# A decoder layer on eight cores: another order of norms, projections and weight loads around the last attention

## The diff under test

- Row buffers: six (TKR) in turn in place of four (TK); t = 3 uses four others, in the memory of the attention's values (VAF). The rows of the next tile are loaded earlier, and the loads of a tile (dL) are spread over eight steps.
- The first LayerNorm's gain and bias are folded with the modulation into two vectors, MDX, which the eviction of dX applies. The transposes dX read the rows before gain and bias, in two halves of two blocks each; GpSimd applies gain and bias to the rows later, beside the gate chunks.
- Down weights: for t = 2 and 3 they are loaded once into the memory of the keys and values (WDK) after the attention and kept.
- The down projection starts after gate product 15 and waits for the last one at step 8; for t = 3 its groups go block by block.
- The second LayerNorm of a tile is placed among the down steps and the next tile's d steps. In the last tile VectorE applies gain and bias to one half of each row block.
- From 20 units before the last tile's attention on, 1.35 blocks per unit. The down projection of t = 2 starts only after the attention.

```diff
+RATE_FFN = 1.35
...
-STEP_W = {"fm": 1.0, "tm": 1.0, "hfm": 0.25, "hr": 1.0, "dT": 0.3, "dO": 1.0, "dX": 0.6, "eG": 1.0, "eU": 1.0, "fD": 0.5,
+STEP_W = {"fm": 1.0, "tm": 1.0, "hfm": 0.25, "hr": 1.0, "dT": 0.3, "dO": 1.0, "dX": 0.5, "eG": 1.0, "eU": 1.0, "fD": 0.5,
...
 def d_steps(t):
-    out = [("dL", t)]
     seq = [("dT", 0), ("dO", 0, 0), ("dO", 0, 1), ("dT", 1), ("dS", 0), ("dO", 1, 0), ("dO", 1, 1), ("dR", 0), ("dT", 2), ("dS", 1),
            ("dO", 2, 0), ("dN", 0), ("dO", 2, 1), ("dR", 1), ("dT", 3), ("dS", 2), ("dO", 3, 0), ("dN", 1), ("dO", 3, 1), ("dR", 2),
-           ("dS", 3), ("dN", 2), ("dR", 3), ("dN", 3)]
-    out += [(x[0], t) + x[1:] for x in seq]
-    out += [("dX", t, kc) for kc in range(8)]
-    return out
+           ("dS", 3), ("dX", 0, 0), ("dN", 2), ("dX", 0, 1), ("dR", 3), ("dX", 0, 2), ("dN", 3), ("dX", 0, 3)]
+    seq += [("dX", 1, kp) for kp in range(4)]
+    return [(x[0], t) + x[1:] for x in seq]
+
+
+def merged(ds, rest, k):
+
+    out, rest = [], list(rest)
+    for s in ds:
+        kind = {"dS": "fS", "dR": "fR", "dN": "fN"}.get(s[0])
+        while kind and any(r[0] == kind for r in rest):
+            out.append(rest.pop(0))
+        out.append(s)
+        out += rest[:k]
+        rest = rest[k:]
+    return out + rest
...
-               [[(j, hf) for j in range(4) for hf in range(2)]]) for t in range(4)}
+               [[(j, hf) for j in range(4) for hf in range(2)]] if t == 2 else
+               [[(j, 0), (j, 1)] for j in range(4)]) for t in range(4)}
...
     def f_groups(t):
+
         out = [[s] for s in e_steps(t)]
+        beside_c = {}
+        if t < 2:
+            beside_c = {(2, 0): ("fS", 0), (2, 1): ("fS", 1), (2, 2): ("fR", 0), (2, 3): ("fR", 1), (2, 4): ("fN", 0),
+                        (2, 6): ("fN", 1), (2, 10): ("fW", 0), (3, 3): ("fW", 1)}
+            rest = [("fS", 2), ("fS", 3), ("fR", 2), ("fR", 3), ("fN", 2), ("fW", 2), ("fN", 3), ("fW", 3)]
+        elif t == 2:
+            rest = [("fU", 0, 0), ("fS", 0), ("fU", 0, 1), ("fR", 0), ("fS", 1), ("fU", 0, 2), ("fN", 0), ("fW", 0), ("fR", 1),
+                    ("fS", 2), ("fU", 0, 3), ("fN", 1), ("fW", 1), ("fR", 2), ("fS", 3), ("fN", 2), ("fW", 2), ("fR", 3),
+                    ("fN", 3), ("fW", 3)]
+        else:
+            for j in range(3):
+                beside_c.update({(j + 1, 0): ("fS", j), (j + 1, 2): ("fR", j), (j + 1, 4): ("fN", j), (j + 1, 6): ("fW", j)})
+            rest = [("fS", 3), ("fR", 3), ("fN", 3), ("fW", 3)]
         for gi, grp in enumerate(FGROUPS[t]):
             for c in range(11):
                 out.append([("fD", t, gi, c)])
-            out.append([("fU", t, gi)])
-            done = [j for j in range(4) if all((j, hf) in sum(FGROUPS[t][:gi + 1], []) for hf in range(2))
-                    and any((j, hf) in grp for hf in range(2))]
-            for j in done:
-                out.append([("fS", t, j)])
-        for j in range(4):
-            out.append([("fR", t, j)])
-            out.append([("fN", t, j)])
-            out.append([("fW", t, j)])
-        return out
-
-    stream += f_groups(0)
-    for t in (1, 2, 3):
-        stream += [[s] for s in d_steps(t)]
+                if t < 2 and gi < 3 and c in (1, 4, 7, 10) and 4 * gi + (c - 1) // 3 < 8:
+                    out.append([("dL", t + 1, 4 * gi + (c - 1) // 3)])
+                if t == 2 and 1 <= c < 9:
+                    out.append([("dL", t + 1, c - 1)])
+                if (gi, c) in beside_c:
+                    x = beside_c[(gi, c)]
+                    out.append([(x[0], t) + x[1:]])
+            if t != 2:
+                for j in sorted({j for j, _ in grp}):
+                    out.append([("fU", t, gi, j)])
+        rest = [(x[0], t) + x[1:] for x in rest]
+        if t == 3:
+            return out + [[s] for s in rest]
+        if t == 2:
+            out += [[rest.pop(0)]]
+        return out + [[s] for s in merged(d_steps(t + 1), rest, 3 if t == 2 else 1)]
+
+    for t in range(4):
         stream += f_groups(t)
...
-    after_unit = {("dL", t): LAST_OF[4 * t + 3] + 4 for t in range(4)}
+    after_unit = {("dL", t, 4): LAST_OF[4 * t + 3] + 4 for t in range(4)}
+    after_unit[("fD", 2, 0, 0)] = 10 ** 9
     after_unit.update({("fm", t, "Q0", 0): U_FIRST[t - 1] for t in (2, 3)})
     i = 0
     n = 0
     while n <= NU + 3:
         pl.it(n)
-        acc += RATE
+        acc += RATE if n < U_FIRST[3] - 20 else RATE_FFN
...
+    WDK = [KTS[:, fc * D:(fc + 1) * D] if fc < 16 else VAS[:, (fc - 16) * D:(fc - 15) * D] for fc in range(NFC)]
+    TK3 = [VAF[:, 3072 + j * D:4096 + j * D] for j in range(4)]
+
+    def tk(t, j):
+
+        return TK3[j] if t == 3 else TKR[(4 * t + j) % NTK]
...
-        def dX(t, kc):
-            key = ("dX", t, kc)
-            e.wait_ge(sm["s_gb"], 2 * (8 * t + 4))
+        def dX(t, jj, kp):
+            key = ("dX", t, jj, kp)
+            e.wait_ge(sm["s_ap"], 2 * (8 * t + 2 * jj + 2))
             bank = bank_free(key)
-            for j in range(4):
-                i = e.transpose(out=bank[:, j * 128:(j + 1) * 128], in_=TK[j][:, kc * 128:(kc + 1) * 128], identity=IDF)
+            for k in range(2):
+                for j in range(2):
+                    c0, kc = k * 256 + j * 128, 2 * kp + k
+                    i = e.transpose(out=bank[:, c0:c0 + 128], in_=tk(t, 2 * jj + j)[:, kc * 128:(kc + 1) * 128],
+                                    identity=IDF)
             i.then_inc(full[B[key]], 1)
...
         def fD(t, gi, c):
             grp = FGROUPS[t][gi]
             keys = [("fd", t, gi, x) for x in range(len(grp))]
+            late = []
+            if t == 2:
+                last = [B[("eU", 2, NFC - 2)], B[("eU", 2, NFC - 1)]]
+                late = [x for x in range(len(grp)) if B[keys[x]] in last]
             if c == 0:
-                for key in keys:
-                    bank_free(key)
-                if gi == 0:
-                    last = ("eU", t, NFC - 1)
-                    e.wait_ge(free[B[last]], K[last] + 1)
-            for hf in group_hfs(grp):
-                w = WD_IX[(t, gi, c, hf)]
-                e.wait_ge(ring("ld_wd", w % NWD), 16 * (w // NWD + 1))
-            for f2 in range(2):
-                fc = 2 * c + f2
-                for x, (j, hf) in enumerate(grp):
+                for x, key in enumerate(keys):
+                    if x not in late:
+                        bank_free(key)
+            if gi == 0 and c in (0, 8):
+                done = ("eU", t, 15 if c == 0 else NFC - 1)
+                e.wait_ge(free[B[done]], K[done] + 1)
+            if t < 2:
+                for hf in group_hfs(grp):
                     w = WD_IX[(t, gi, c, hf)]
-                    i = mm(PB[B[keys[x]]][:, :], ACTT[:, fc, j * 128:(j + 1) * 128], WDR[w % NWD][:, f2, :], fc == 0,
-                           fc == NFC - 1)
-                    if fc == NFC - 1:
-                        i.then_inc(full[B[keys[x]]], 1)
-            if c < 10:
+                    e.wait_ge(ring("ld_wd", w % NWD), 16 * (w // NWD + 1))
+            elif t == 2:
+                e.wait_ge(ring("ld_wr", c), 32)
+
+            def chunk(cc, xs):
+                for f2 in range(2):
+                    fc = 2 * cc + f2
+                    for x in xs:
+                        j, hf = grp[x]
+                        if t < 2:
+                            w = WDR[WD_IX[(t, gi, cc, hf)] % NWD][:, f2, :]
+                        else:
+                            w = WDK[fc][:, hf * 512:(hf + 1) * 512]
+                        i = mm(PB[B[keys[x]]][:, :], ACTT[:, fc, j * 128:(j + 1) * 128], w, fc == 0, fc == NFC - 1)
+                        if fc == NFC - 1:
+                            i.then_inc(full[B[keys[x]]], 1)
+                return i
+
+            if late and c < 3:
+                chunk(c, [x for x in range(len(grp)) if x not in late])
+                return
+            if late and c == 3:
+                for x in late:
+                    bank_free(keys[x])
+                for cc in range(3):
+                    chunk(cc, late)
+            i = chunk(c, range(len(grp)))
+            if c < 10 and t < 2:
                 i.then_inc(sm["fdc"], 1)
...
+            if x >= 28:
+                r = r[:, 0:512]
+                e.wait_ge(sm["s_ap"], 2 * (x + 1))
+                vtt(r, r, LN2G[:, 0:512], ALU.mult).then_inc(sm["s_gd"], 1)
+                e.wait_ge(sm["s_gd"], 2 * j + 1)
+                vtt(r, r, LN2B[:, 0:512], ALU.add).then_inc(sm["s_gd"], 1)
...
+        def dX(t, jj, kp):
+            key = ("dX", t, jj, kp)
             bank = is_full(key)
-            if t == 0:
-                for c in (6, 7, 8, 9):
-                    own_done(("mg", c))
-            vts(H2T[:, kc, :], bank[:, :], MODP[:, 32 + kc:33 + kc], MODP[:, 24 + kc:25 + kc], ALU.mult,
-                ALU.add).then_inc(free[B[key]], 1)
+            for k in range(2):
+                kc = 2 * kp + k
```

(186 more changed lines are left out.)

40 lines of the change are left out of this document (13 added, 27 removed), and 2 rows, old and new, of the table sem_names.

## What the kernel has to compute

```python
def stick_breaking_attention(q, k, v):          # 8 heads x 64, blocks of 128 rows
    z = jnp.einsum('bhqd,bhkd->bhqk', qi, kf) * scale
    log_beta = jax.nn.log_sigmoid(z)
    log_one_minus = jnp.where(causal, jax.nn.log_sigmoid(-z), 0.0)
    tail = lax.cumsum(log_one_minus, axis=3, reverse=True) - log_one_minus
    w = jnp.where(causal, jnp.exp(log_beta + tail), 0.0)
    return jnp.einsum('bhqk,bhkd->bhqd', w, vf)
...
def conv_glu_ffn(h, w_ff_gate, w_ff_up, conv_w, conv_b, w_down):
    gate = h @ w_ff_gate
    up = h @ w_ff_up
    gp = jnp.pad(gate, ((0, 0), (CONV_WIDTH - 1, 0), (0, 0)))
    conv = sum(gp[:, i:i + S, :] * conv_w[i] for i in range(CONV_WIDTH)) + conv_b
    return (jax.nn.silu(conv) * up) @ w_down
...
        h = x * (1.0 + scale_a) + shift_a
        y = hybrid_mixer(h, ...)                 # attention and gated linear attention, then @ w_out
        x = layer_norm(DEEPNORM_ALPHA * x + (1.0 + gate_a) * y, ln1_g[l], ln1_b[l])
        h = x * (1.0 + scale_f) + shift_f
        y = conv_glu_ffn(h, w_ff_gate[l], w_ff_up[l], conv_w[l], conv_b[l], w_down[l])
        x = layer_norm(DEEPNORM_ALPHA * x + (1.0 + gate_f) * y, ln2_g[l], ln2_b[l])
```

## Baseline

| | |
|---|---|
| time, median of three runs | 2331.22 us (2323.14 to 2428.97) |
| profiled execution, its own time | 2333.58 us |
| its span, slowest core (core 2) | 2332.0 us |
| spans of the eight cores | 2298.9 to 2332.0 us |
| mean granted TensorE clock, core 2 | 0.834 |
| TensorE matmul busy | 1572.6 us, 67% |
| VectorE / ScalarE / GpSimd busy | 1160.0 / 1084.5 / 521.7 us |
| the last attention unit ends near | 1857 us |

### Profiler output for the unedited kernel

One profiled execution on the slowest core, in us unless ns is written; L12 is line 12 of the kernel. 1 busy time (PEld: TensorE's weight loads), 2 busy tenths in 40 slices (PEclk: granted clock), 3 DMA queues, 4 the chain that ended last, 5 costly groups with the idle time before them and its releaser, 6 DMA issues.

```text
span 2332.0 us, 34386 instructions; the slowest of 8 cores (2298.9 to 2332.0 us)
## 1 busy us (share of the span) xinstructions
PE 1572.6 (67%) x9640; PEld 747.0 (32%) x9640; DVE 1160.0 (50%) x2228; ACT 1084.5 (47%) x1557; POOL 521.7 (22%) x433
## 2 busy tenths in 40 slices
PE   1785677666866778556455887936888837853983
PEld 1342333233333333233222333313333313321431
DVE  4343454445554565333346676336565447733843
ACT  0351101445655558356436787835889602400420
POOL 1142411110331032100004222033111043224223
PEclk9896678778886899766678999968999968986996
DMA  9553436332552244100013664541222533323432
GB/s 279 132 103 110 107 90 147 85 67 62 132 142 49 54 109 116 62 20 3 28 40 82 117 127 95 153 153 35 69 73 75 158 134 111 106 92 137 128 108 72
DMA packets 125145, 231.19 MB, mean 99 GB/s; under 512 B 25299, under 2 KB 35332, under 8 KB 121894
## 3 DMA queue, kind: packets, MB, share of 16 engines
q1 hardware_dynamic: 105110, 187.72, 25.5%
q0 software_dynamic: 19280, 37.10, 10.8%
q10 hardware_dynamic: 576, 4.19, 0.5%
HBM read 233.91 MB, written 32.15 MB: 114 GB/s over the span
## 4 chain that ended last, share of the span: by engine, by line
PE 42%; DVE 18%; issue 13%; ACT 11%; DMA 8%; POOL 6%; DVEq 1%; POOLq 1%; SPq 1%; ACTq 0%
PE PP L787 30%; PE PP L791 8%; POOL ARENA L1942 5%; DVE ARENA L1416 4%; DVE ARENA L1413 4%; DVE ARENA L1410 3%; ACT ES L1215 3%; ACT ARENA L1215 3%; PE PP L862 3%; ACT SP L1215 2%; ACT WT L1215 2%; DVE OACC L1413 2%; DMA ARENA<-w_ada 2%; DMA KT<-w_ada 1%; DVE ARENA L1419 1%
## 5 line engine op out<-in xcount | busy, mean ns | idle before, releaser
L787 PE MATMUL PP<-ARENA 128*128 128x512 bf16 (+7 forms) x4352 | 988.1, 380 | 153.9 <-DVE ARENA L1413 36.1
L1942 POOL TENSOR_TENSOR ARENA<-ARENA 128x512 f32<-128x512 f32 (+3 forms) x247 | 387.6, 1574 | 1238.5 <-ACT ARENA L1215 475.3
L787 PEld LDWEIGHTS PP<-ARENA 128*128 128x128 bf16 (+3 forms) x4352 | 415.9, 103 | 691.0 <-issue 335.2
L1215 ACT ACTIVATE ES<-PP 128x1024 f32<-128x1024 f32 (+3 forms) x320 | 285.8, 893 | 381.6 <-PE PP L791 274.5
L1215 ACT ACTIVATE ARENA<-ARENA 128x512 f32<-128x512 f32 (+1 forms) x347 | 218.4, 629 | 280.6 <-DVE ARENA L1419 129.3
L1215 ACT ACTIVATE WT<-PP 128x1024 bf16<-128x1024 f32 (+3 forms) x320 | 285.7, 893 | 73.7 <-PE PP L791 71.8
L1215 ACT ACTIVATE SP<-ES 128x1024 bf16<-128x1024 f32 (+3 forms) x320 | 296.6, 927 | 0.3 <-issue 0.2
L791 PE MATMUL PP<-SP,CBF 128*128 128x512 bf16 (+2 forms) x960 | 267.7, 394 | 8.6 <-ACT SP L1215 8.4
L787 PE MATMUL PP<-QT,KT 64*128 64x512 bf16 (+3 forms) x640 | 129.8, 385 | 189.2 <-ACT WT L1215 180.9
L1419 DVE COPY ARENA<-PP 128x512 f32<-128x512 f32 (+5 forms) x137 | 77.9, 569 | 225.8 <-PE PP L787 130.6
L862 PE MATMUL PP<-VA,WT 128*128 128x65 bf16 x2176 | 132.8, 204 | 49.5 <-DVE OACC L1413 49.3
(11 more groups left out here) (105 smaller groups left out, 1211.2 us busy)
## 6 DMA issues: line engine op xcount, KB each, us to landing
ARENA<-wd_s SPq DMA_DIRECT2D x132, 256.0 KB, 3.0
ARENA<-wg_s SPq DMA_DIRECT2D x66, 256.0 KB, 2.7
ARENA<-wu_s SPq DMA_DIRECT2D x66, 256.0 KB, 2.7
ARENA<-w_ada SPq DMA_DIRECT2D x64, 256.0 KB, 3.1
ARENA<-wfm POOLq DMA_DIRECT2D x48, 256.0 KB, 5.4
ARENA<-wtm POOLq DMA_DIRECT2D x12, 1024.0 KB, 9.2
ARENA<-w_down SPq DMA_DIRECT2D x44, 256.0 KB, 3.5
KT<-xt SPq DMA_DIRECT2D x32, 256.0 KB, 4.1
```

Of the source, the lines that this page charges most:

```text
L787: return e.matmul(out, lhsT=lhsT, rhs=rhs, start=start, stop=stop)
L1215: return e.activation(out=out, in_=in_, func=func, bias=bias, scale=scale)
L1942: return e.tensor_tensor(out=out, in0=in0, in1=in1, op=op)
```

## On the chip

Faster: a run takes 7.1% less time than it did.

The kernel after takes 0.929 of the time of the kernel before (95% interval 0.922 to 0.937): 165 us less than 2331 us, by the ratio. The profiled execution took 2161.77 us. The forecast was 2200 us, between 2135 and 2265 us. Some executions of both kernels had one half of the chip at a lower granted clock (2274 us was one of the change's times); the ratio compares the others.

What follows compares the result with a forecast made beforehand. The prediction took TensorE's in-order queue, stopped by every wait for a row normalisation, as the limit in the last attention and after it. 2331 - 137 - 22 - 9 + 37 = 2200 us, between 2135 and 2265 us.

Steps and rivals of the forecast that it cites:

- the time lay in stops behind norms and loads: Last attention and after: TensorE's in-order queue stops at every wait for a row normalisation; 137 us and 22 us come back.
- 69 us before the first transposes of the last two row tiles: Behind the attention: of 78.9 us waiting for second LayerNorm, gain, bias and loads, only 10 us stay.
- the start of the down projection and the end of the span: Behind the attention: the 20.6 us before down projections vanish; of 38.8 us after the last matmul, 14 stay.
- What the stop consists of: Before a row tile's first transposes: previous tile's second LayerNorm, GpSimd gain and bias, and loads run alone; 78.9 us, two times.
- 22 us come back inside the attention: Inside the attention: the same kind of stop, 34 ES instructions in 100 us instead of 50, loses 32 us; 22 back.
- The 22 us that the forecast had for second transposes: Last two row tiles: of 32.3 us waiting for gain and bias before the second transposes, 10 us stay.
- the higher rate gives 9 us: Attention units: 40 blocks move from the tail, saving 69 us there and costing 60 us beside the attention; 9 us gained.
- 37 us would be lost to short evictions, gains beside the gate chain and unhidden norm steps: Estimated loss: twice as many short transpose evictions, GpSimd gains beside the gate chain, norm steps t = 3's projection cannot hide.
- 137 us of stops gone: Behind the attention: stops before first and second transposes, before the down projection and at the span's end shrink by 137 us.
- The way to slower: Between attention units: new GpSimd and norm steps lengthen 148 units by 1.3 us, tail saves only 100; about 2364 us, chance 0.02.

## Looking back

### Why the prediction was right

The main cause of the measured outcome: TensorE no longer stops for 27 to 42 us between row tiles. The kernel ran at 0.929 of the time before, 165 us less, while TensorE's busy time stayed (1572.6 and 1571.1 us). With the order between row tiles alone put back (second LayerNorm, stores, next loads, then projection) it took 0.970, so that order is worth 94 us, give or take 20. With the first LayerNorm's gain and bias back ahead of the transposes it took 0.941: 27 us, give or take 20. With the early start of the down projection and the block-by-block end undone it took 0.944: 33 us, give or take 18. Together 154 of 165 us.

**That the time lay in stops behind norms and loads: right.** The forecast summed what it expected to come back: 69 us before the first transposes of the last two row tiles plus 22 us for the same stop in the attention, 91 us; measured 94 us. In the rows the waits before the first transposes of the last two row tiles were 36.9 and 42.0 us. After, they are replaced by 15.4 us of waits inside the projection of the last one (such waits were some 5 us a row tile before). For the start of the down projection and the end of the span it had 45 us; measured 33 us.

**What the stop consists of: named loosely.** The forecast said that norm, gain and loads run alone. The chain shows an order of queues: the load of the attention's output (8 to 9 us) needs nothing of the norm, but was issued behind four stores that wait for some 20 us of GpSimd's gain and bias. In the change its own buffers and an earlier place in the plan let it go ahead. The run with the order put back kept all buffers and still had stops of 36.7 to 42.3 us, so with the buffers alone the stops stay; how much the earlier loads and how much the place of the norm steps give was not separated.

**That 22 us come back inside the attention: too low, the first size that missed.** With the old rate of 1.08 put back alone, the new kernel's attention ended with the same work done earlier than before: 47 us between the cores where it ended last, 41 us by the medians of the eight cores. The forecast counted only the stop of 27 us before one row tile's first transposes. The kernel before also stood still twice before second transposes in the attention, for GpSimd's gain and bias (1230 to 1850 us of core 2: total us, times, longest us):

```profile
PE PP L1031 <- POOL ARENA L1942: 28.6, 2, 14.3
PE PP L1011 <- DMA ARENA<-on_s: 27.1, 1, 27.1
```

The 22 us that the forecast had for second transposes are those of the last two row tiles alone; the 27 us measured for the folded gain and bias are of all four.

**That the higher rate gives 9 us: not seen, and both of its prices were too low.** The forecast let 40 blocks leave the part behind the attention for 69 us and cost 60 us in the attention. With 1.08 in place of 1.35 the new kernel took 0.929 as well. The part behind the attention was 87 us longer and the attention 88 us shorter. The work that moved was sized well: 336 matmuls, 71 us of TensorE's busy time. What the forecast left out is that one row tile's stops moved with it, 16 us. And the attention hid none of it that can be seen. ScalarE's instructions on the attention's scores were 42 in 100 us between 1700 and 1800 us, and 52 with the rate of 1.08. The idle time seen in a unit before was not filled: in the last attention TensorE waited 41.0 us for ScalarE's weights (WT) with 1.35 and 37.4 us with 1.08. In the old kernel the higher rate alone gave 0.995, 12 us.

**That 37 us would be lost to short evictions, gains beside the gate chain and unhidden norm steps: the step that missed most.** It was an estimate with no row behind it. With it the forecast had the part behind the attention 100 us shorter at the old rate (137 us of stops gone, less these 37); it was 125.5 us shorter, so some 12 of the 37 us were lost. The gate chain (the 22 chunks of gate and up products, 352 matmuls) of the last row tile takes 78.02 us with the gains beside it and took 76.13 us without; in the run with the early start and the block-by-block end undone, which has the gains beside it, it took 76.13 us too. So the gains cost it nothing. The wait before the transposes' second half is 5.30 us, where 16 us stood before them.

With these sizes the sum is 2331 - 41 - 125 = 2165 us, and 0.929 of 2331 is 2166. The forecast's 2200 us are 35 us above it: 19 from the attention and 25 from the 37 us, less the 9 us for the rate. So the errors lay partly against each other.

**The way to slower did not open.** It wanted each of 148 units 1.3 us longer and a tail that saves only 100 us. The higher rate made the attention 88 us longer, 0.6 us a unit. The attention ended near 1898 us instead of 1858 us, with more work done in it, and the part behind it went from 474 us to 262 us.

Open: the kept down weights were not tried alone, and about 11 us of the 165 are not assigned, less than the three differences are uncertain by. The loads of down weights that the part behind the attention waited for before cost about 3 us in all.

### What to carry to other kernels

When an engine with an in-order queue waits for a load, follow the chain back past the transfer to its issue: a load that needs nothing can stand behind a store that waits for a slow engine. Moving work from a tail into a stage whose own chain has gaps gains only if the stage does not grow by as much; time both ends, as here 87 us left one and 88 us came to the other. A loss in a forecast needs a row as much as a gain does. And a stop that is found in one stage is to be looked for in every stage where its steps can run: here 28.6 us of the same kind stood inside the attention, uncounted.

### What the runs showed of the hardware

VectorE's apply on 128 x 1024 f32 took 0.81 us while GpSimd was idle and up to 2.20 us while GpSimd worked on the row before. VectorE and GpSimd, kernel after:

```profile
1984.45 0.81 DVE L1488 TENSOR_SCALAR ARENA<-ARENA,DST 128x1024 f32<-128x1024 f32 x1
...
1989.44 1.36 DVE L1488 TENSOR_SCALAR ARENA<-ARENA,DST 128x1024 f32<-128x1024 f32 x1
...
1994.15 2.18 DVE L1488 TENSOR_SCALAR ARENA<-ARENA,DST 128x1024 f32<-128x1024 f32 x1
1996.25 0.67 DVE L1494 SCALAR_TENSOR_TENSOR VA<-VA,PP 128x512 f32<-128x512 f32 x1
...
1997.16 2.20 DVE L1488 TENSOR_SCALAR ARENA<-ARENA,DST 128x1024 f32<-128x1024 f32 x1
```

```profile
1985.41 4.84 POOL L2036 TENSOR_TENSOR ARENA<-ARENA 128x1024 f32<-128x1024 f32 x2 [43.21 <-DVE ARENA L1488]
1990.94 4.83 POOL L2036 TENSOR_TENSOR ARENA<-ARENA 128x1024 f32<-128x1024 f32 x2 [0.69 <-DVE ARENA L1488]
1996.47 9.89 POOL L2036 TENSOR_TENSOR ARENA<-ARENA 128x1024 f32<-128x1024 f32 x4 [0.69 <-DVE ARENA L1488]
```

The apply that starts at 1994.15 ends at 1996.33, 0.56 us after GpSimd's pair of instructions (1990.94 + 4.83 = 1995.77). The one that starts at 1989.44 ends at 1990.80, 0.55 us after the pair before (1985.41 + 4.84 = 1990.25). An eviction from PSUM between them keeps its 0.67 us. The Trainium skill's page "SBUF — State Buffer", section "Who interferes with whom", says that a VectorE instruction in a mode with two ports and a GpSimd instruction exclude one another, and that the second to start waits until the first is done. The trace agrees: 1.36 and 2.18 us in place of 0.81, each ending soon after GpSimd's instruction. That the apply runs in such a mode is not shown directly; it does 1,024 columns in 0.81 us, and the form that reads PSUM needs 0.81 us for 512. Two such applies stand ahead of the eviction for which TensorE waits 7.01 us; that is part of what is left between t = 2 and t = 3.

TensorE's granted clock differed between cores of one execution near the end. With the rate of 1.08, core 3 ran the 352 gate and up matmuls of t = 3 in 78.14 us. Core 6 of the same execution took 91.28 us, at a granted clock of 0.81 in this window (2050 to 2130 us; the columns are length, busy time of each engine, clock, DMA share and GB/s):

```profile
2050.00:2130.00 80.00, 80.00 (x306) 33.17 (x305) 56.19 (x81) 28.34 (x47) 33.93 (x22) 0.81 0.29 83
```

Core 7 had 0.81 there as well, while cores 4 and 5 had 1.00. That is 13 us on one core and none on another, as much as an effect one may be looking for. The two rates were therefore compared on cores at a like clock (0.858 and 0.863 over the span). At the full clock of 2.4 GHz (1.00 from 1950 to 2020 us) a matmul of 512 columns took 76.13 / 352 = 0.216 us in the kernel before. The Trainium skill's page "TensorE: Matmul & The Clock Gate", section "Wait — 56ns, not 53.3ns?", gives 215.7 ns from start to start at that clock, and the trace agrees.
